# The forget gate of a gated linear recurrence: ten GpSimd passes a head, or two VectorE passes

### Which function is being tuned?

```python
def prep(hh):
    q, v, zf, zb, g = jnp.split(hh @ w_in, 5, axis=-1)
    q = jax.nn.silu(q.astype(F32))
    def forget(z):
        f = lb + (1.0 - lb) * jax.nn.sigmoid(z.astype(F32))
        return _heads(jnp.log(f)), _heads(1.0 - f)
    return _heads(q), _heads(v.astype(F32)), forget(zf), forget(zb), g
```

### Which lines change?

The affine pass of each block and gate on GpSimd (ten a head) goes. VectorE makes one pass over each token unit directly ahead of the unit's scans, and counts it in the scans' semaphore; the rates keep a semaphore of their own.

```diff
-        def pool_forget(e, h, bi, i):
-            k = (h * 5 + bi) * 4 + i
-            sv = su_view(bi, i)
-            e.wait_ge(a_ev, k + 1)
-            e.tensor_scalar(out=sv, in0=sv, scalar1=c1v[:, h:h + 1], scalar2=c0v[:, h:h + 1], op0=ALU.mult, op1=ALU.add).then_inc(g_FR, 1)
...
+        def dve_forget(e, h, u):
+            e.wait_ge(a_ev, 20 * h + (7, 19)[u])
+            e.tensor_scalar(out=su[u], in0=su[u], scalar1=c1v[:, h:h + 1], scalar2=c0v[:, h:h + 1], op0=ALU.mult, op1=ALU.add).then_inc(v_scan, 1)
...
         def dve_scan(e, h, u, g):
             if g == 0:
-                e.wait_ge(g_FR, 13 * h + (3, 9)[u])
+                e.wait_ge(v_scan, 10 * h + 5 * u + 1)
...
-            elif g == 1:
-                e.wait_ge(g_FR, 13 * h + (4, 10)[u])
...
-                if g == 2:
-                    e.wait_ge(g_FR, 13 * h + (4, 10)[u])
...
         def pool_heads(e):
-                if hp < NH:
-                    for bi in range(2):
-                        pool_forget(e, hp, bi, 1)
-                        pool_forget(e, hp, bi, 2)
                 pool_states(e, ha, range(1, 4))
-                if hp < NH:
-                    pool_forget(e, hp, 2, 1)
-                    pool_forget(e, hp, 2, 2)
                 pool_states(e, ha, range(4, 8))
-                if hp < NH:
-                    pool_forget(e, hp, 3, 1)
-                    pool_forget(e, hp, 3, 2)
...
         def dve_heads(e):
                 dve_states(e, ha, range(0, 2))
                 if hp < NH:
+                    dve_forget(e, hp, 0)
                     for g in (0, 2, 1, 3):
                         dve_scan(e, hp, 0, g)
...
+                dve_forget(e, hp, 1)
                 for g in (0, 2, 1, 3):
                     dve_scan(e, hp, 1, g)
```

More of the change, by code:

```diff
@@ L260, in build_nc @@
         v_v, v_scan, v_Q, v_K, v_T, v_P, v_ro, v_O = [sem("v_" + n) for n in ("v", "scan", "Q", "K", "T", "P", "ro", "O")]
-        v_ex, g_FR, g_S, a_S = [sem(n) for n in ("v_ex", "g_FR", "g_S", "a_S")]
+        v_ex, g_R, g_S, a_S = [sem(n) for n in ("v_ex", "g_R", "g_S", "a_S")]
         c_seq = sem("c_seq")
@@ L505, in pool_rates @@
                 e.wait_ge(a_S, 12 * h)
-            e.tensor_tensor(out=Rv[:, 1:18], in0=AFv[:, 1:18], in1=BFv[:, 0:17], op=ALU.mult).then_inc(g_FR, 1)
-            e.tensor_tensor(out=Rv[:, 18:35], in0=ABv[:, 0:17], in1=BBv[:, 1:18], op=ALU.mult).then_inc(g_FR, 1)
-            e.tensor_tensor(out=Rv[:, 35:36], in0=ABv[:, 17:18], in1=BBv[:, 0:1], op=ALU.mult).then_inc(g_FR, 1)
+            e.tensor_tensor(out=Rv[:, 1:18], in0=AFv[:, 1:18], in1=BFv[:, 0:17], op=ALU.mult).then_inc(g_R, 1)
+            e.tensor_tensor(out=Rv[:, 18:35], in0=ABv[:, 0:17], in1=BBv[:, 1:18], op=ALU.mult).then_inc(g_R, 1)
+            e.tensor_tensor(out=Rv[:, 35:36], in0=ABv[:, 17:18], in1=BBv[:, 0:1], op=ALU.mult).then_inc(g_R, 1)
         def pool_states(e, h, js):
@@ L512, in pool_states @@
                 if j == 1:
-                    e.wait_ge(g_FR, 13 * h + 13)
+                    e.wait_ge(g_R, 3 * h + 3)
                     if h > 0:
@@ L525, in pool_heads @@
             load_wv(e, 0)
-            for bi in range(5):
-                pool_forget(e, 0, bi, 1)
-                pool_forget(e, 0, bi, 2)
             load_wq(e, 1, 0)
@@ L554, in pool_heads @@
                 if hp < NH:
-                    pool_forget(e, hp, 4, 1)
                     if hp + 1 < NH:
                         load_wq(e, hp + 1, 0)
-                    pool_forget(e, hp, 4, 2)
                     if hp + 1 < NH:
@@ L1218, in act_inverse @@
             w = TU[u][1] * 128
-            e.wait_ge(v_scan, 8 * h + 4 * u + 4)
+            e.wait_ge(v_scan, 10 * h + 5 * u + 5)
             if h == 0:
@@ L1613, in dve_ends @@
             d4 = du[u].rearrange("p (g c j) -> p g c j", g=4, j=64)
-            e.wait_ge(v_scan, 8 * h + 4 * u + 4)
+            e.wait_ge(v_scan, 10 * h + 5 * u + 5)
             if h > 0 and u == 0:
-                e.wait_ge(g_FR, 13 * h)
+                e.wait_ge(g_R, 3 * h)
             e.tensor_tensor(out=AFv[:, c0:c0 + n], in0=f4[:, 2, :, 0], in1=d4[:, 2, :, 0], op=ALU.mult).then_inc(v_ex, 1)
```

### What does the profiler show before the change?

One profiled execution on the slowest core, in us unless ns is written; L12 is line 12 of the kernel. 1 busy time (PEld: TensorE's weight loads), 2 busy tenths in 40 slices (PEclk: granted clock), 3 DMA queues, 4 the chain that ended last, 5 costly groups with the idle time before them and its releaser, 6 DMA issues.

```text
span 1972.0 us, 35318 instructions; the slowest of 8 cores (1929.5 to 1972.0 us)
## 1 busy us (share of the span) xinstructions
PE 1651.5 (84%) x10464; PEld 874.1 (44%) x10464; DVE 1515.1 (77%) x1956; ACT 1308.6 (66%) x1811; POOL 538.3 (27%) x730
## 2 busy tenths in 40 slices
PE   2689999999898999989995899787877877875887
PEld 0356556655565555556554444332322322322333
DVE  2776777768787777787677566559999999996986
ACT  2755657556676666775566333389999999998622
POOL 1124433433334434334332100003324223232000
PEclk9699988889999999998877799988898898898889
DMA  9423144313543345442142865222312313216336
GB/s 208 105 33 47 35 58 62 52 29 55 72 62 49 45 53 67 56 52 32 30 83 66 176 210 201 54 26 33 52 24 36 50 22 52 34 16 179 77 119 207
DMA packets 159762, 143.89 MB, mean 73 GB/s; under 512 B 100548, under 2 KB 133444, under 8 KB 157782
## 3 DMA queue, kind: packets, MB, share of 16 engines
q0 software_dynamic: 75200, 54.53, 22.2%
q1 hardware_dynamic: 81304, 78.69, 14.4%
q10 hardware_dynamic: 3072, 8.39, 1.3%
HBM read 164.20 MB, written 40.30 MB: 104 GB/s over the span
## 4 chain that ended last, share of the span: by engine, by line
PE 44%; issue 19%; DVE 18%; ACT 14%; POOLq 2%; DMA 1%; POOL 1%; DVEq 1%; ACTq 0%; SPq 0%
PE ps L778 19%; PE ps L659 6%; PE ps L701 5%; DVE arena L1608 3%; PE ps L801 3%; DVE arena L1821 3%; DVE arena L1601 2%; PE ps L1050 2%; ACT arena L1392 2%; ACT arena L1389 2%; POOLq L466 2%; DVE arena L1566 2%; PE ps L991 2%; ACT arena L1351 1%; ACT arena L1233 1%
## 5 line engine op out<-in xcount | busy, mean ns | idle before, releaser
L778 PE MATMUL ps<-arena 128*128 128x512 bf16 (+1 forms) x2560 | 571.0, 378 | 19.4 <-ACT arena L1205 17.6
L778 PEld LDWEIGHTS ps<-arena 128*128 128x128 bf16 x2560 | 250.1, 102 | 277.2 <-issue 128.6
L499 POOL TENSOR_SCALAR arena<-arena,small 128x512 f32<-128x512 f32 (+1 forms) x160 | 187.1, 1171 | 419.1 <-ACT arena L1205 417.9
L1050 PE MATMUL ps<-arena 128*128 128x512 bf16 (+1 forms) x640 | 173.9, 388 | 56.1 <-ACT arena L1351 51.0
L991 PE MATMUL ps<-arena 128*128 128x512 bf16 (+1 forms) x640 | 156.8, 413 | 68.9 <-DVE arena L1748 65.9
L1566 DVE SCALAR_TENSOR_TENSOR arena<-arena,small,ps 128x128 f32<-128x128 f32 x512 | 148.4, 344 | 50.4 <-PE ps L833 28.2
L1351 ACT ACTIVATE arena<-ps,rgvh 128x512 f32<-128x512 f32 (+1 forms) x320 | 179.3, 654 | 10.9 <-PE ps L1050 7.0
L1205 ACT ACTIVATE arena<-ps 128x512 f32<-128x512 f32 (+1 forms) x160 | 85.4, 554 | 143.1 <-PE ps L778 142.9
L801 PE MATMUL ps<-arena 128*128 128x256 bf16 x1152 | 143.9, 281 | 23.5 <-DVE arena L1574 23.5
L574 POOL TENSOR_TENSOR arena<-arena 128x2048 f32<-128x2048 f32 x14 | 63.5, 4533 | 362.5 <-DVE arena L1797 362.5
L519 POOL TENSOR_SCALAR arena<-arena,small 128x128 bf16<-128x128 f32 x352 | 125.6, 371 | 118.3 <-DVE arena L1566 62.9
(11 more groups left out here) (174 smaller groups left out, 3283.7 us busy)
## 6 DMA issues: line engine op xcount, KB each, us to landing
arena<-hgw POOLq DMA_DIRECT2D x32, 512.0 KB, 10.1
arena<-adaw POOLq DMA_DIRECT2D x12, 1024.0 KB, 10.3
arena<-x SPq DMA_DIRECT2D x4, 2048.0 KB, 33.1
arena<-rgw POOLq DMA_DIRECT2D x32, 256.0 KB, 7.8
arena<-x SPq DMA_DIRECT2D x16, 512.0 KB, 5.3
x<-arena SPq DMA_DIRECT2D x16, 512.0 KB, 3.0
arena<-x SPq DMA_DIRECT2D x64, 128.0 KB, 4.8
out<-arena ACTq DMA_DIRECT2D x64, 128.0 KB, 2.9
```

The lines of the kernel that those rows point to most:

```text
L499: e.tensor_scalar(out=sv, in0=sv, scalar1=c1v[:, h:h + 1], scalar2=c0v[:, h:h + 1], op0=ALU.mult, op1=ALU.add).then_inc(g_FR, 1)
L778: mm = e.matmul(pj_bank(h, t)[:, 0:sz], lhsT=wq[:, kc, i * 128:(i + 1) * 128], rhs=hT0[:, kc, s0:s0 + sz], start=(kc == 0), stop=(kc == 7))
L1050: mm = e.matmul(PU[u % 3][:, 0:sz], lhsT=axb[hh % 2][:, (axi * 2 + d) * 2 + ic, ao * 128:(ao + 1) * 128], rhs=xcb[hh % 2][:, ic, s0:s0 + s ...
```

### How fast was the old version?

| what | us |
|---|---|
| median of 3 runs (1945.64 to 2039.66) | 1962.04 |
| the profiled execution: its time | 1973.54 |
| its span (slowest core) | 1972.0 |
| PE busy | 1651.5 (84%) |
| DVE busy | 1515.1 (77%) |
| ACT busy | 1308.6 (66%) |
| POOL busy | 538.3 (27%) |
| chain that ended last: PE 44%, issue 19%, DVE 18%, ACT 14%, POOL 1% | |
| of it: DVE L1608 3%, DVE L1601 2% (scans), DVE L1566 2% | |

### What did the forecast say?

The prediction took TensorE as the pace, with two hand-overs to VectorE a step. Pass cost of none to 25 us, less a 4 to 9 us gain, gave -9 to +21; it took +2: 1963 us, range 1938 to 1990.

### Faster or slower?

New time over old: 1.0226, so slower.

The changed kernel takes 1998.42 us (median; 1994.52 to 2037.07) against 1953.84 us for the kernel before (4 runs, with one that ran beside it). The ratio is 1.0226, with a 95% interval of 1.0184 to 1.0269: slower by 2.3%, about 45 us. The loss is clear of the noise; whether it is more than 2% is not, as the interval reaches down to 1.8%. The range forecast was 1938 to 1990 us.

What follows compares the result with a forecast made beforehand.

Steps and rivals of the forecast that it cites:

- What bounds the head steps: Sixteen head steps: TensorE sets the pace, 90% and more busy, handing over to VectorE twice in each, mid-step and at the end.
- The first pass costs nothing or almost nothing: VectorE's pass over 2048 elements, ahead of a 1.88 us wait for scores: at most 0.4 us is left of it.
- The second pass falls into VectorE's waits for ScalarE, which leave at most 1.3 us: VectorE's pass over 2560 elements comes ahead of 1.31 and 0.25 us waits for ScalarE; at most 1.3 us is left.
- TensorE has a queue of projections over most of the shift: In the head steps, queued projections keep TensorE busy while VectorE runs later; the reason given for taking +2 us.
- The size of the passes: Two VectorE passes a head, at most 2.3 and 2.8 us, 82 us in all; about half as long by the skill.
- The gain of 4 to 9 us from GpSimd: Removing 160 GpSimd passes saves VectorE's 4.3 us wait on them and part of 4.8 us on state multiplications queued behind.
- The other side: Rival: value-bank copies behind the second scans stall TensorE by the whole passes, 5.1 us in 15 steps, 2038 us; slower by over 2% 0.11.
- The last sum: Whole kernel: from a span of -9 to +21 us the prediction took +2 and forecast 1963 us.

### Why was the prediction wrong?

The main cause of the measured outcome: VectorE's second forget pass stands directly ahead of the scans of the second token unit, and behind those scans lies the copy that frees the only PSUM bank for value projections. TensorE waits for that copy in every step with value work. In one such step its wait grew from 1.32 to 3.32 us, and the projection behind the wait took 3.30 us in place of 1.91 us. With the second pass alone on VectorE the kernel took 1.0218 times the time before; with the first pass alone, 1.0007; with both passes on VectorE, but one value copy moved ahead of the second pass and its scans and the next directly behind them, 1.0071. The change as made: 1.0226. In the loop of 15 head steps, timed on one core, this was 886.0 us before, 935.4 us with the change, 931.7, 884.6 and 891.5 us with the three variants.

Point by point:

- *What bounds the head steps.* The prediction named TensorE as the pace, with two hand-overs to VectorE a step, and the copies that free the value bank as one of them. That was right.
- *The first pass costs nothing or almost nothing.* Right. It fell into the wait for scores, which went from 1.88 to 0.36 us in the step looked at, and alone on VectorE it changed the time by no more than the measurement is uncertain.
- *The second pass falls into VectorE's waits for ScalarE, which leave at most 1.3 us.* This is the step that failed. Waits of 1.31 and 0.25 us that come later in VectorE's queue were booked as spare, against a pass of at most 2.8 us. They were no spare time: ScalarE waited for a TensorE matmul, this one was queued behind the value projection, and the projection waited for VectorE's copy, which the pass had just pushed back. The wait moved with the pass and the longer of the two grew to 2.00 us. The whole 1.99 us of the pass came through, and the slower matmuls on top.
- *TensorE has a queue of projections over most of the shift.* It has one, but behind the value units in program order, so it could not start earlier.
- *The size of the passes.* The bound, 2.3 and 2.8 us from an operation with two tensor sources at 1.11 ns an element, was too high: 1.34 and 1.61 us, 0.65 and 0.63 ns an element, plus 0.38 us until the scan behind. The Trainium skill, "VectorE: DVE Perf Modes", section "Mode 2×_2P — use both read ports for one tensor", says that one-source fp32 work from SBUF to SBUF gives two results a cycle; the trace agrees, by 0.63 against 1.11 ns an element. So the passes were shorter than the bound, and the kernel still fell outside the range.
- *A term that was missing: the clock.* Behind waits of some 3 us TensorE's granted clock fell from the upper level (2.4 GHz) to the lower (1.2 GHz) for some microseconds: it was 1.00 ahead of the wait of 3.32 us and 0.50 in the unit behind it, and over 160 to 1000 us 0.96 where it had been 1.00. With 12 matmuls whose result is not used put into the wait the mean was 0.99, the projection was back at 1.91 us, and the loop of 15 steps was 17 us shorter: a third of its loss of 49 us. The Trainium skill, "TensorE: Matmul & The Clock Gate", Part 1, says the same of the direction: the throttled state is the default, and activity releases it. The whole kernel took 1979.53 in place of 1998.42 us, but the intervals of the two ratios overlap (1.0083 to 1.0288 and 1.0184 to 1.0269), so it is the loop that shows it.
- *The gain of 4 to 9 us from GpSimd.* Most of it did not come. VectorE's wait on the GpSimd passes, 4.3 us in all, ended when ScalarE's state multiplications were also just done; with the passes gone VectorE waits for those, 10.7 us where it was 7.4 us. Its wait for GpSimd's own state multiplications went from 4.8 to 2.8 us. So 3 us went from these waits, and no run shows them in the time.
- *The other side.* The prediction's rival named this mechanism, the value copies behind the scans, but priced it at 5.1 us a step and 2038 us. It was 3.3 us a step in the loop, from the second pass and the clock alone: the first pass cost nothing and the second was shorter than its bound, while the clock was not in the price. The mechanism deserved far more than the 0.11 that was given to "slower by over 2%".
- *The last sum.* The prediction added 2 us to a median of 1962.04 us, which is 1964 and not 1963 us. With one more run that median became 1953.84 us. Neither bears on the outcome.

### What carries over to other kernels?

An idle gap on an engine is spare only if what ends it does not depend on what you insert ahead of it: follow the releaser back, across engines, until it leaves the inserted work or returns to it. When work is added to an engine that hands over single buffers, look first for the small operation right behind the insertion that frees one, and move that ahead; here moving two copies took the kernel from 1.0226 to 1.0071 times the time before (1998.42 to 1962.76 us). Moving only the first one (1982.7 us) moved the wait to the next in the steps with a fifth value unit, so count the hand-overs in every kind of step.

### What did the runs show of the hardware?

- A lengthened wait of TensorE cost more than itself, but the length of the one wait does not tell when. In the changed kernel the 16 matmuls of 256 columns behind ten waits of 2.93 to 3.50 us took 2.36 to 3.30 us, against 1.91 us. With the second pass alone on VectorE, 16 such matmuls behind a wait of 3.16 us took 1.91 us, and the 48 matmuls of 512 columns that came later took 12.21 in place of 10.52 us. With both copies moved, such a unit behind a wait of 1.90 us took 3.26 us, at a granted clock of 0.50 from 926 to 928 us. In the kernel before, where waits for the value copy were 1.54 us at most, every unit took 1.91 us on the same core, and once 48 projections took 12.21 us.
- A VectorE scan that waits for the affine pass directly ahead of it starts 0.38 us after the pass (30 times, 11.3 us in all), while operations that wait for a scan or a readout directly ahead start after 0.17 us.
- On core 5 the GpSimd passes took 1292 ns in the mean for 512 elements a partition and 548 ns for 256; VectorE did 2560 in 1.61 us.
